# Second FFN of a two-block kernel: six pairs by seven products, squares on ScalarE, sums interleaved

## The chip, the cores and the metric

One core of a Trainium2 chip runs the whole program. The metric is the device time of one execution in microseconds, the median of three runs. Two blocks of a network, 256 tokens of width 2048, all in fp32 on single-pass matmuls.

## The reference, cut to what matters

```
def second_block(x, ..., g_ff, w_ff1, w_ff2):
    ...
    h2 = rms_norm(x, g_ff[l])
    x = x + jnp.square(jax.nn.relu(h2 @ w_ff1[l])) @ w_ff2[l]
    return x
```

`w_ff1` is 2048 x 8192, `w_ff2` 8192 x 2048; the change lies in this FFN, the second of the kernel.

## The kernel before

**Split operands.** An fp32 product is made of three matmuls: high by high, low by high, high by low, where the high part is the operand rounded to the matmul's format and the low part is the rest. The tokens' parts lie ready (`lhs_hi`, `lhs_lo`); a weight is loaded by SyncE into a ring `raw`, ScalarE copies its high part into `w_hi` (L846, L1181), VectorE subtracts to get `w_lo` (L1504, L2039). The rings `w_hi` and `w_lo` have four slots (granules of two chunks of 128 rows by 512 columns); ScalarE may fill a slot once TensorE's count `gran_used` shows the granule four earlier as used. Every engine runs its instructions in the order in which the code issues them, and semaphores alone join the engines.

**Turns.** Blocks of 512 of the 8192 hidden columns; the first two are made ahead, then seven turns (0 to 6; turns 1 to 5 are a loop, turn 6 is written out as `ffn2_last`). A turn makes two hidden blocks (16 chunks of 128 rows by two column blocks), and then multiplies the two hidden blocks of the turn before by `w_ff2`, four panels of 512 columns (`gemm`, four granules of 12 matmuls each), each added into `xres` by VectorE (`add_x`, L1942).

**Pairs.** The 16 chunks are eight pairs, u = 0 to 7. A pair is a product of a 2x2 block matrix (two token halves by two chunks) with a 2x2 block matrix of weights (two chunks by two column blocks B11, B12, B21, B22). `ordinary` makes it by eight products, 24 matmuls; `seven` by seven products (Winograd's form), 21 matmuls. The seven need sums of weights, made per pair by VectorE in `sums_seven`: T1 = B11 - B12 and T3 = B11 - B21 in one instruction of 1024 elements (L2026), T2 = B21 - T1 (L2030), T4 = B22 - T2 (L2032), with a drain (a halt until the engine's writes have landed) between them; ScalarE makes their high parts (`hi_sums`, L1190), VectorE the low ones (`lo_sums`, L2048, over the memory of the sums themselves). There are two buffers for sums, taken in turn: the sums of a pair wait on `t_used`, which TensorE raises with the last matmul of a pair, until the pair two before it (of those by seven) is done. They also need sums of the tokens ("forms" S1 to S4), made once: `s_hi`, `s_lo` for pairs 1, 3, 5, 7, and apart from them `first_hi`, `first_lo` for pair 0. In turn 0 pairs 1, 3, 5, 7 go by seven (`SEVEN`); in turns 1 to 6 pairs 0, 1, 3, 5, 7 (`FIVE`).

**Accumulators.** The sums of the products stand in bank pairs `pair0`, `pair1` and in `aux`. After pair 7 VectorE's `recombine` puts them together (L2062 to L2073): its first instruction waits on `products`, a count that the last pair raises after its first product, after S2T2 and after S3T3, empties the first bank pair and raises `evac_done`, for which the next panel on that pair waits (`bank_free`). Then relu and square: ScalarE makes relu(h / rms) into `act_f` (L1440), VectorE multiplies h / rms by it (L2428, L2435), transposes (`flip`, L2008), and GpSimd moves the 32x32 blocks by DMA; `hid_turn` (ScalarE L1155, VectorE L2001) splits them for the next turn's panels.

## Time and profile before

| | |
|---|---|
| median of 3 runs | 2571.66 us (2571.47 to 2571.77) |
| profiled execution | 2571.57 us, span 2569.9 us |
| TensorE | busy 2564.9 us, 100% of the span, 11501 matmuls, clock 1.00 |
| TensorE weight loads | 2134.8 us, 83%, beside the matmuls |
| VectorE | 2014.7 us, 78% |
| ScalarE | 1450.5 us, 56% |
| GpSimd | 538.1 us, 21% |
| HBM | 503.75 MB read, 197 GB/s over the span |

Busy is the union of an engine's instructions. A matmul's end is modelled, so for TensorE the starts count: of 512 columns they stand about 0.227 us apart.

### The profile page before, as it was taken

What the parts mean: (1) busy time and instruction counts of PE and PEld (TensorE: products, weight loads), DVE (VectorE), ACT (ScalarE), POOL (GpSimd) and SP (SyncE); (2) the same over time, 40 slices, a digit from 0 to 9 for tenths busy, and PEclk for the clock granted to TensorE, in tenths of its full rate; (3) what the DMA queues carried; (4) which work ended last, traced back from release to release, by engine and by line L of the source; (5) the groups of instructions that cost most, each with busy time, mean ns of one, the idle gap of its engine ahead of it and who ended that gap; (6) DMA issues with size and microseconds to landing.
All of it is one profiled execution on the core that took longest, in us unless ns stands there. A gap on an engine that the chain in (4) does not pass through costs nothing.

```text
span 2569.9 us, 34187 instructions
## 1 busy us (share of the span) xinstructions
PE 2564.9 (100%) x11501; PEld 2134.8 (83%) x11501; DVE 2014.7 (78%) x2102; ACT 1450.5 (56%) x1615; POOL 538.1 (21%) x1034
## 2 busy tenths in 40 slices
PE   9999999999999999999999999999999999999999
PEld 8888888888888888888888888888888888888888
DVE  6767888666988888888887655566679988998895
ACT  5546666445565555555554557774455555555553
POOL 2212221233111212222124120003322112211121
PEclk9999999999999999999999999999999999999999
DMA  8666766766688888888787655556666766666664
GB/s 274 210 206 212 216 194 211 251 215 209 214 238 240 247 243 240 246 246 242 236 280 238 210 183 195 174 190 213 222 202 215 229 207 222 200 222 207 216 218 155
DMA packets 291153, 564.76 MB, mean 220 GB/s; under 512 B 28512, under 2 KB 41872, under 8 KB 290544
## 3 DMA queue, kind: packets, MB, share of 16 engines
q1 hardware_dynamic: 247616, 502.25, 59.0%
q0 software_dynamic: 43264, 61.18, 10.6%
q8 instruction: 57, 0.93, 0.2%
q14 instruction: 40, 0.33, 0.0%
q10 hardware_dynamic: 176, 0.07, 0.0%
HBM read 503.75 MB, written 2.10 MB: 197 GB/s over the span
## 4 chain that ended last, share of the span: by engine, by line
PE 100%; DMA 0%; DVE 0%; ACTq 0%; issue 0%
PE pair L2496 23%; PE pair L2501 23%; PE pair L2505 23%; PE pair L2786 8%; PE aux L2786 6%; PE aux L2771 3%; PE aux L2768 3%; PE aux L2765 3%; PE pair L2765 1%; PE pair L2771 1%; PE pair L2768 1%; PE aux L2663 0%; PE aux L2658 0%; PE pair L2576 0%; PE pair L2583 0%; PE pair L2580 0%
## 5 line engine op out<-in xcount | busy, mean ns | idle before, releaser
L846 ACT ACTIVATE w_hi<-raw 128x1024 fp32r<-128x1024 f32 (+1 forms) x786 | 817.9, 1053 | 703.6 <-PE pair L2505 559.7
L1504 DVE TENSOR_TENSOR w_lo<-raw,w_hi 128x1024 fp32r<-128x1024 f32 (+1 forms) x788 | 937.1, 1214 | 333.6 <-ACT w_hi L846 314.9
L2496 PE MATMUL pair<-w_hi,lhs_hi 128*128 128x512 f32 x1568 | 422.5, 391 | 0.0
L2505 PE MATMUL pair<-w_lo,lhs_hi 128*128 128x512 f32 x1568 | 419.7, 389 | 0.0
L2501 PE MATMUL pair<-w_hi,lhs_lo 128*128 128x512 f32 x1568 | 419.4, 389 | 0.0
L767 POOL DMA_DIRECT2D arena<-arena x528 | 263.3, 604 | 664.6 <-DVE arena L2008 305.3
L2505 PEld LDWEIGHTS pair<-w_lo,lhs_hi 128*128 128x128 f32 x1568 | 294.0, 188 | 62.2 <-DVE w_lo L1504 1.0
L2501 PEld LDWEIGHTS pair<-w_hi,lhs_lo 128*128 128x128 f32 x1568 | 294.3, 188 | 61.7
L2496 PEld LDWEIGHTS pair<-w_hi,lhs_hi 128*128 128x128 f32 x1568 | 292.1, 188 | 59.7 <-issue 0.5
L2496 PE MATMUL pair<-w_hi,low_hi 128*128 128x512 f32 (+1 forms) x992 | 263.4, 387 | 0.0
L2501 PE MATMUL pair<-w_hi,low_lo 128*128 128x512 f32 (+1 forms) x992 | 262.0, 386 | 0.0
L2505 PE MATMUL pair<-w_lo,low_hi 128*128 128x512 f32 (+1 forms) x992 | 261.7, 385 | 0.0
L2501 PEld LDWEIGHTS pair<-w_hi,low_lo 128*128 128x128 f32 x992 | 185.7, 188 | 36.3
L2505 PEld LDWEIGHTS pair<-w_lo,low_hi 128*128 128x128 f32 x992 | 185.5, 188 | 36.3
L2496 PEld LDWEIGHTS pair<-w_hi,low_hi 128*128 128x128 f32 x992 | 185.5, 188 | 36.1
L1181 ACT ACTIVATE w_hi<-raw 128x1536 fp32r<-128x1536 f32 x74 | 110.3, 1490 | 160.3 <-PE aux L2786 93.9
L778 POOL DMA_DIRECT2D arena<-arena x256 | 125.5, 498 | 252.8 <-DVE arena L1550 182.7
L2048 DVE TENSOR_TENSOR t_lo<-t_sum,t_hi 128x1024 fp32r<-128x1024 f32 x148 | 174.7, 1218 | 1.4 <-issue 1.1
L1190 ACT ACTIVATE t_hi<-t_sum 128x1024 fp32r<-128x1024 f32 x148 | 150.5, 1051 | 26.0 <-PE aux L2786 18.2
L2039 DVE TENSOR_TENSOR w_lo<-raw,w_hi 128x1536 fp32r<-128x1536 f32 x74 | 130.1, 1758 | 33.0 <-ACT w_hi L1181 18.4
L787 POOL DMA_DIRECT2D xres<-sums x36 | 46.8, 1314 | 437.5 <-ACT sums L1200 398.7
L2768 PE MATMUL aux<-w_hi,lhs_lo 128*128 128x512 f32 x372 | 124.6, 389 | 0.0
(366 smaller groups left out, 3243.9 us busy)
## 6 DMA issues: line engine op xcount, KB each, us to landing
raw<-in_w_ff SPq DMA_DIRECT2D x128, 1024.0 KB, 5.2
raw<-in_w_in SPq DMA_DIRECT2D x118, 1024.0 KB, 5.5
raw<-in_w_ffn_down SPq DMA_DIRECT2D x44, 1024.0 KB, 5.1
raw<-in_w_ffn_gate SPq DMA_DIRECT2D x80, 512.0 KB, 6.7
raw<-in_w_ffn_up SPq DMA_DIRECT2D x80, 512.0 KB, 7.7
raw<-in_w_out SPq DMA_DIRECT2D x32, 1024.0 KB, 5.7
arena<-arena POOLq DMA_DIRECT2D x840, 32.0 KB, 4.4
xres<-sums POOLq DMA_DIRECT2D x36, 512.0 KB, 9.5
```

The lines of the kernel that those rows point to most:

```text
L767: pool.dma_start(dst[f * 32:(f + 1) * 32, a], src[a * 32:(a + 1) * 32, f]).then_inc(moved, 16)
L778: pool.dma_start(turn_t[n % 2][f * 32:(f + 1) * 32, a], turn_x[n % 2][a * 32:(a + 1) * 32, f]).then_inc(row_moved[n % 2], 16)
L846: nc.scalar.activation(w_hi[:, at.slot(p, k), :, 0:width], raw[:, at.raw_slot(p, k), 2 * h:2 * h + 2, 0:width], ACT.Copy).then_inc(hi_read ...
L1190: nc.scalar.activation(t_high[:, 2 * h:2 * h + 2], t[:, 2 * h:2 * h + 2], ACT.Copy).then_inc(t_hi_ready, 1)
L1504: v.tensor_tensor(w_lo[:, at.slot(p, k), :, 0:n], raw[:, at.raw_slot(p, k), 2 * h:2 * h + 2, 0:n], w_hi[:, at.slot(p, k), :, 0:n].bitcast( ...
L2039: v.tensor_tensor(two_slots(w_lo, at, p, k)[:, 1:4], raw[:, at.raw_slot(p, k), 1:4], two_slots(w_hi, at, p, k)[:, 1:4].bitcast(F32), ALU.s ...
L2048: v.tensor_tensor(t_low[:, 2 * h:2 * h + 2], t[:, 2 * h:2 * h + 2], t_high[:, 2 * h:2 * h + 2].bitcast(F32), ALU.subtract).then_inc(t_lo_r ...
L2496: nc.tensor.matmul(ps[:, t, 0:n], hi_t[:, ch, tok], w_hi[:, s, c, 0:n], start=(begin or start and k == 0) and c == 0, stop=False)
L2501: nc.tensor.matmul(ps[:, t, 0:n], lo_t[:, ch, tok], w_hi[:, s, c, 0:n], start=False, stop=False)
L2505: mm = nc.tensor.matmul(ps[:, t, 0:n], hi_t[:, ch, tok], w_lo[:, s, c, 0:n], start=False, stop=stop and 2 * k + c == (end or kch) - 1)
L2768: nc.tensor.matmul(bank[t, w], lhs_lo[:, ch, tok], w_hi[:, s, w, :], start=False, stop=False)
L2786: mm = nc.tensor.matmul(bank, s, t, start=fresh and first and a, stop=last and z)
```

## The change

In turns 1 to 6 pair 6 too goes by seven products (`FIVE` becomes `SIX`). It needs forms of its own (`six_hi`, `six_lo`), made in turn 0 beside those of pair 0 (now `zero_hi`, `zero_lo`) by `pair_forms`. The seven products of every pair stand in another order: S4T-block third, S2T2 after S1T1 and S3T3. In turns 1 to 6 the drains between the weight sums are replaced by waits on the sums' own semaphores (`t_sum_ready`, `t_second`), with other instructions between them. `recombine` waits there for the third count of `products`, and low parts of the next panel and a `hid_turn` stand between its first instruction and the rest. The squares are made by ScalarE in place (`relu_squares`), so VectorE no longer multiplies. The first panel down waits for each half of the hidden rows apart.

```diff
-FIVE = (0, 1, 3, 5, 7)
+SIX = (0, 1, 3, 5, 6, 7)
...
+            def relu_squares(rows):
                 for t in range(TOK):
-                    nc.scalar.activation(dst[:, t, :], src[t], ACT.Relu, scale=x_inv[:, t:t + 1])
+                    nc.scalar.activation(rows[:, t, :], rows[:, t, :], ACT.Relu, scale=x_inv[:, t:t + 1])
+                act.drain()
+                nc.scalar.activation(rows, rows, ACT.Square)
                 act.drain().then_inc(act_ready, 1)
...
+            def sum_2(at, u, i):
...
+                dve.wait_ge(t_sum_ready, sevens(i, u, SIX) * 2 + 1)
+                v.tensor_tensor(t[:, T2], raw[:, at.raw_slot(p, k), B21], t[:, T1], ALU.subtract).then_inc(t_second, 1)
+            def sum_4(at, u, i):
...
+                dve.wait_ge(t_second, i * 4 + m)
+                v.tensor_tensor(t[:, T4], raw[:, at.raw_slot(p, k), B22], t[:, T2], ALU.subtract).then_inc(t_sum_ready, 1)
...
+            def blocks_summed(at, u, i):
+                dve.wait_ge(t_sum_ready, sevens(i, u, SIX) * 2 + 2)
+                lo_blocks(at, u)
...
-                dve.wait_ge(products, i * 3 + 2)
+                dve.wait_ge(products, i * 3 + (3 if units == SIX else 2))
                 v.tensor_tensor(hid, q0[:], first_product.unsqueeze(1).broadcast_to([P, 2, N]), ALU.add)
                 dve.drain().then_inc(evac_done, 1)
+                between()
...
+                    sum_4(at, 5, n)
+                    sums_13(at, 6, n)
+                    blocks_summed(at, 5, n)
+                    lo_sums(5, n, units, (1,))
+                    sum_2(at, 6, n)
+                    low_13(6, n)
+                    sum_4(at, 6, n)
+                    blocks_summed(at, 6, n)
+                    sums_13(at, 7, n)
+                    lo_sums(6, n, units, (1,))
+                    sum_2(at, 7, n)
+                    sum_4(at, 7, n)
+                    blocks_summed(at, 7, n)
+                    lo_sums(7, n, units)
+                    recombine(at, n, 0, units, second_half)
...
-                    v.scalar_tensor_tensor(hid[:, t, :], hid[:, t, :], x_inv[:, t:t + 1],
-                                           gates[:, t, :], ALU.mult, ALU.mult)
-                dve.drain().then_inc(hid_ready, 1)
...
-                    sums_seven(nxt, 1, n + 1, False, True, lambda: lo_blocks(nxt, 0))
+                    sums_seven(nxt, 1, n + 1, SIX)
+                    lo_blocks(nxt, 0)
+                    lo_sums(1, n + 1, SIX, (0,))
                     add_x(at, 5, 3 * N)
-                    lo_sums(1, n + 1, True, (0,))
                     lo_blocks(nxt, 1)
...
-                pe.wait_ge(t_lo_ready, sevens(i, u, five) * 2 + 2)
-                mm = product(q0[:, 1, :], form(S2), sum_of(T2), True)
+                product(aux[:, 3, :], form(S4), block_of(B21), fresh).then_inc(gran_used, 2)
+                if last and not fresh:
+                    second().then_inc(products, 1)
+                if u == 0:
+                    bank_free(at, 1)
+                pe.wait_ge(t_lo_ready, sevens(i, u, units) * 2 + 1)
+                product(q1[:, 0, :], form(S1), sum_of(T1), True)
+                mm = product(q1[:, 1, :], form(S3), sum_of(T3), True)
                 if last:
                     mm.then_inc(products, 1)
...
+                if not last:
+                    second()
+                elif fresh:
+                    second().then_inc(products, 1)
+                product(aux[:, 2, :], tokens(1, c + 1), sum_of(T4), fresh).then_inc(t_used, 1)
```

VectorE in the last turn, from the low parts of pair 6 to the first instruction of the recombination, before: `t_sum_78` and `t_sum_79` are the two buffers of sums, `t_lo_76` and `t_lo_77` their low parts, `arena<-pair` the recombination.

```order
L1504 TENSOR_TENSOR w_lo<-raw,w_hi 128x1024 [waits hi_ready] x2
L2026 TENSOR_TENSOR t_sum_78<-raw 128x1024 [waits t_used,raw_loaded3]
L2030 TENSOR_TENSOR t_sum_78<-raw,t_sum_78 128x512
L2032 TENSOR_TENSOR t_sum_78<-raw,t_sum_78 128x512
L2039 TENSOR_TENSOR w_lo<-raw,w_hi 128x1536 [waits hi_ready]
L2048 TENSOR_TENSOR t_lo_76<-t_sum_78,t_hi 128x1024 [waits t_hi_ready] x2
L2001 TENSOR_TENSOR low_lo<-arena,low_hi 128x1024 [waits hid_hi_ready]
L1504 TENSOR_TENSOR w_lo<-raw,w_hi 128x1024 [waits hi_ready] x2
L2062 TENSOR_TENSOR arena<-pair,arena 128x1024 [waits products,product_copied]
```

The same place of the change, from the last low sums of pair 5:

```order
L2073 TENSOR_TENSOR t_lo_77<-t_sum_79,t_hi_80 128x1024 [waits t_hi_ready]
L2091 TENSOR_TENSOR t_sum_78<-raw,t_sum_78 128x512 [waits t_sum_ready]
L2073 TENSOR_TENSOR t_lo_76<-t_sum_78,t_hi 128x1024 [waits t_hi_ready,t_second]
L2099 TENSOR_TENSOR t_sum_78<-raw,t_sum_78 128x512 [waits t_second]
L2064 TENSOR_TENSOR w_lo<-raw,w_hi 128x1536 [waits hi_ready,t_sum_ready]
L2083 TENSOR_TENSOR t_sum_79<-raw 128x1024 [waits t_used,raw_loaded3]
L2073 TENSOR_TENSOR t_lo_76<-t_sum_78,t_hi 128x1024 [waits t_hi_ready]
L2091 TENSOR_TENSOR t_sum_79<-raw,t_sum_79 128x512 [waits t_sum_ready]
L2099 TENSOR_TENSOR t_sum_79<-raw,t_sum_79 128x512 [waits t_second]
L2064 TENSOR_TENSOR w_lo<-raw,w_hi 128x1536 [waits hi_ready,t_sum_ready]
L2073 TENSOR_TENSOR t_lo_77<-t_sum_79,t_hi_80 128x1024 [waits t_hi_ready] x2
L2123 TENSOR_TENSOR arena<-pair,arena 128x1024 [waits products,product_copied]
```

Pair 6 has sums and low blocks of its own; those of pair 7 (`t_sum_79`) begin behind the low blocks of pair 6, and the next panel's low parts and the `low_lo` of `hid_turn` no longer stand ahead of the recombination.

TensorE in pair 7 of the last turn, matmuls 7 to 18 of 21, before (`s_hi` by `w` is the S4 product, `s_hi` by `t` those of S2T2, S1T1, S3T3 in that order):

```order
L2786 MATMUL pair<-t_hi,s_hi 128x512 [waits t_lo_ready]
L2786 MATMUL pair<-t_hi,s_lo 128x512
L2786 MATMUL pair<-t_lo_76,s_hi 128x512
L2786 MATMUL aux<-w_hi,s_hi 128x512
L2786 MATMUL aux<-w_hi,s_lo 128x512
L2786 MATMUL aux<-w_lo,s_hi 128x512
L2786 MATMUL pair<-t_hi,s_hi 128x512
L2786 MATMUL pair<-t_hi,s_lo 128x512
L2786 MATMUL pair<-t_lo_76,s_hi 128x512
L2786 MATMUL pair<-t_hi,s_hi 128x512
L2786 MATMUL pair<-t_hi,s_lo 128x512
L2786 MATMUL pair<-t_lo_76,s_hi 128x512
```

And of the change, the same matmuls:

```order
L2882 MATMUL aux<-w_hi,s_hi 128x512
L2882 MATMUL aux<-w_hi,s_lo 128x512
L2882 MATMUL aux<-w_lo,s_hi 128x512
L2882 MATMUL pair<-t_hi_80,s_hi 128x512 [waits t_lo_ready]
L2882 MATMUL pair<-t_hi_80,s_lo 128x512
L2882 MATMUL pair<-t_lo_77,s_hi 128x512
L2882 MATMUL pair<-t_hi_80,s_hi 128x512
L2882 MATMUL pair<-t_hi_80,s_lo 128x512
L2882 MATMUL pair<-t_lo_77,s_hi 128x512
L2882 MATMUL pair<-t_hi_80,s_hi 128x512 [waits t_lo_ready]
L2882 MATMUL pair<-t_hi_80,s_lo 128x512
L2882 MATMUL pair<-t_lo_77,s_hi 128x512
```

The S4 product has moved to third place and S2T2 to sixth, with a wait of its own.

VectorE at the boundary from turn 0 to turn 1, from the add of the third panel, before (`t_sum_79` are pair 1's sums, the first `w_lo` pair 0's blocks, the second pair 1's):

```order
L1942 TENSOR_TENSOR xres<-xres,pair 128x2x512 [waits gran_used]
L2026 TENSOR_TENSOR t_sum_79<-raw 128x1024 [waits t_used,raw_loaded1]
L2039 TENSOR_TENSOR w_lo<-raw,w_hi 128x1536 [waits hi_ready]
L2030 TENSOR_TENSOR t_sum_79<-raw,t_sum_79 128x512
L2032 TENSOR_TENSOR t_sum_79<-raw,t_sum_79 128x512
L1942 TENSOR_TENSOR xres<-xres,pair 128x2x512 [waits gran_used]
L2048 TENSOR_TENSOR t_lo_77<-t_sum_79,t_hi_80 128x1024 [waits t_hi_ready]
L2039 TENSOR_TENSOR w_lo<-raw,w_hi 128x1536 [waits hi_ready]
L2048 TENSOR_TENSOR t_lo_77<-t_sum_79,t_hi_80 128x1024 [waits t_hi_ready]
```

And of the change:

```order
L1968 TENSOR_TENSOR xres<-xres,pair 128x2x512 [waits gran_used]
L2052 TENSOR_TENSOR t_sum_79<-raw 128x1024 [waits t_used,raw_loaded1]
L2055 TENSOR_TENSOR t_sum_79<-raw,t_sum_79 128x512
L2057 TENSOR_TENSOR t_sum_79<-raw,t_sum_79 128x512
L2064 TENSOR_TENSOR w_lo<-raw,w_hi 128x1536 [waits hi_ready]
L2073 TENSOR_TENSOR t_lo_77<-t_sum_79,t_hi_80 128x1024 [waits t_hi_ready]
L1968 TENSOR_TENSOR xres<-xres,pair 128x2x512 [waits gran_used]
L2064 TENSOR_TENSOR w_lo<-raw,w_hi 128x1536 [waits hi_ready]
L2073 TENSOR_TENSOR t_lo_77<-t_sum_79,t_hi_80 128x1024 [waits t_hi_ready]
```

Pair 0's low blocks have moved behind pair 1's T2 and T4, and the add into `xres` behind the first low sums of pair 1.

## Rows read from the trace of the kernel before

**Rows 1.** The page: its part 1, and its part 4 on the chain that ended last.
```profile
PE 2564.9 (100%) x11501; PEld 2134.8 (83%) x11501; DVE 2014.7 (78%) x2102; ACT 1450.5 (56%) x1615; POOL 538.1 (21%) x1034
...
PE 100%; DMA 0%; DVE 0%; ACTq 0%; issue 0%
```

**Rows 2.** Windows of one turn of the second FFN, all engines.
```profile
core 0: us, PE busy (x) PEld busy (x) DVE busy (x) ACT busy (x) POOL busy (x), PEclk, DMA share, GB/s
...
2103.00:2187.00 84.00, 84.00 (x372) 69.48 (x371) 75.81 (x71) 45.25 (x44) 15.67 (x32) 1.00 0.66 212
```

**Rows 3.** TensorE's timeline, pair 0 of two turns: start, us, line.
```profile
2105.80 0.39 PE L2786 MATMUL pair<-t_hi,first_hi 128*128 128x512 f32 x1
...
2108.60 0.39 PE L2786 MATMUL aux<-t_hi,lhs_hi 128*128 128x512 f32 x1
...
2189.52 0.39 PE L2786 MATMUL pair<-t_hi,first_hi 128*128 128x512 f32 x1
```

**Rows 4.** TensorE's timeline, pair 7 and the panel behind it.
```profile
2139.88 0.39 PE L2786 MATMUL aux<-w_hi,lhs_hi 128*128 128x512 f32 x1
...
2143.73 0.39 PE L2786 MATMUL pair<-t_lo,s_hi 128*128 128x512 f32 x1
...
2144.64 0.62 PE L2496 MATMUL pair<-w_hi,low_hi 128*128 128x512 f32 x2
```

**Rows 5.** VectorE's groups by form over turns 1 to 6.
```profile
L2428 DVE SCALAR_TENSOR_TENSOR arena<-arena,small 128x512 f32<-128x512 f32 x12 | 8.4, 744 | 0.0
```

**Rows 6.** VectorE's timeline, pair 5, and ScalarE's row that its sums release.
```profile
2122.71 1.22 DVE L2026 TENSOR_TENSOR t_sum<-raw 128x1024 f32<-128x1024 f32 x1
...
2124.82 0.69 DVE L2032 TENSOR_TENSOR t_sum<-raw,t_sum 128x512 f32<-128x512 f32 x1
2125.78 1.76 DVE L2039 TENSOR_TENSOR w_lo<-raw,w_hi 128x1536 fp32r<-128x1536 f32 x1 [0.26 <-issue]
2127.45 2.35 DVE L2048 TENSOR_TENSOR t_lo<-t_sum,t_hi 128x1024 fp32r<-128x1024 f32 x2
2129.72 1.22 DVE L1504 TENSOR_TENSOR w_lo<-raw,w_hi 128x1024 fp32r<-128x1024 f32 x1
...
2125.58 1.06 ACT L1190 ACTIVATE t_hi<-t_sum 128x1024 fp32r<-128x1024 f32 x1 [0.53 <-DVEq L2033]
```

**Rows 7.** VectorE's timeline at the recombination, and ScalarE's relu behind it.
```profile
2144.16 1.22 DVE L2065 TENSOR_TENSOR arena<-pair,arena 128x1024 f32<-128x1024 f32 x1 [0.40 <-PE pair L2786]
...
2148.59 2.36 DVE L1504 TENSOR_TENSOR w_lo<-raw,w_hi 128x1024 fp32r<-128x1024 f32 x2 [0.19 <-issue]
...
2148.47 1.34 ACT L1440 ACTIVATE arena<-arena,small 128x512 f32<-128x512 f32 x2 [3.66 <-DVEq L2077]
```

**Rows 8.** The timeline where TensorE waits for VectorE, in the first block.
```profile
235.06 3.49 DVE L1504 TENSOR_TENSOR w_lo<-raw,w_hi 128x1024 fp32r<-128x1024 f32 x3 [0.59 <-issue]
...
236.34 1.20 PE L2505 MATMUL pair<-w_lo,lhs_hi 128*128 128x512 f32 x4
...
237.37 0.39 PE L2496 MATMUL pair<-w_hi,lhs_hi 128*128 128x512 f32 x1
```

**Rows 9.** VectorE's timeline and TensorE's first matmul at a turn's boundary.
```profile
2181.98 1.21 DVE L1942 TENSOR_TENSOR xres<-xres,pair 128x1024 f32<-128x1024 f32 x1
2183.38 1.22 DVE L2026 TENSOR_TENSOR t_sum<-raw 128x1024 f32<-128x1024 f32 x1 [0.19 <-issue]
...
2188.36 1.22 DVE L1942 TENSOR_TENSOR xres<-xres,pair 128x1024 f32<-128x1024 f32 x1 [0.34 <-PE pair L2505]
...
2188.16 0.39 PE L2786 MATMUL aux<-w_hi,lhs_hi 128*128 128x512 f32 x1
```

**Rows 10.** VectorE's timeline, the low part of pair 0's forms, turn 0.
```profile
2003.95 0.65 DVE L2449 TENSOR_TENSOR first_lo<-first_sum,first_hi 128x512 fp32r<-128x512 f32 x1
2004.72 2.36 DVE L1504 TENSOR_TENSOR w_lo<-raw,w_hi 128x1024 fp32r<-128x1024 f32 x2
```

**Rows 11.** The window of the kernel's first 5 us.
```profile
0.00:5.00 5.00, 3.36 (x14) 3.06 (x14) 0.71 (x3) 1.28 (x1) 0.20 (x4) 1.00 0.50 139
```

331 lines of the change are left out of this document (197 added, 134 removed).

## The prediction

> **What bounds the kernel now.** I read the page first. TensorE is busy for 2564.9 of 2569.9 us, and the chain that ended last is TensorE for 100% [rows 1]. So time moves in two ways only: fewer matmuls, or TensorE made to wait where it does not wait now. The windows by turn then show one turn of the second FFN: TensorE 84.00 of 84.00 us at granted clock 1.00, VectorE 75.81, ScalarE 45.25 [rows 2]. VectorE has 8 us of slack in a turn; the question is whether the slack lies where TensorE needs it. A turn lasts 2189.52 - 2105.80 = 83.72 us [rows 3], for 369 matmuls. A pair by seven products (21 matmuls) takes 2144.64 - 2139.88 = 4.76 us, 0.2267 us each [rows 4]; by eight (24), 5.44 us. Those on the forms kept apart for pair 0 are slower: 12 in 2.80 us, 0.2333 each [rows 3].
>
> **What it removes.** In six turns (five of the loop and the last) pair 6 goes from 24 to 21 matmuls: 18 x 0.2267 = -4.08 us. Pair 6's forms also lie apart; if they cost what pair 0's cost, 12 x 0.0067 = +0.08 us a turn. Net -0.60 a turn, -3.6 us in all. This is the most that the change can give. No transfer is added, and SyncE's loads stay released by the same low parts.
>
> **What else changes hides or does not.** The squares leave VectorE: two instructions of 744 ns a turn [rows 5], as many again on another line, and some drains, about 3 us. Pair 6 by seven adds there 1.14 + 0.69 + 0.69 us of weight sums and two low parts of 1.14, and swaps two low parts of 1024 elements for one of 1536, 1.68: +4.2. VectorE is at some 77 us of 83, so no bound by its total. ScalarE gets two squares of 1024 elements a turn, about 1.06 us each by its row of that size [rows 6]; it idles nearly half the turn, so they cost nothing unless the high part behind the first square comes late. By the working of step 3 below that is ready about 18.3 us after pair 7 starts and wanted at 19.3, so it just hides; uncovered it would cost its lateness. In the eleven turns that keep four pairs by seven (ten of the first FFN, turn 0) the count that frees the bank rises with the 12th matmul of the last pair instead of the 9th: 11 x 0.2267 + 0.43 + 1.22 + 0.13 = 4.27 us into a pair of 4.76 (durations below), so this hides by 0.5.
>
> What costs is four places where TensorE will stand. I worked each forward from the last event that TensorE itself sets.
>
> **Delays used.** VectorE starts 0.43 us after the start of the matmul that it waits for (2143.73 to 2144.16) [rows 4, 7], so 0.20 after the next matmul would start. From the end of a low part to the matmul that waits for it: 235.06 + 1.22 to 236.34, 0.06 us; and the four matmuls after such a stop took 1.03 us, not 0.91, so each stop costs 0.10 to 0.12 more [rows 8]; I take 0.10. From a drain's end to another engine: 2124.82 + 0.69 to 2125.58, 0.07 [rows 6]. Instructions of 1024 elements start 1.135 us apart when nothing is between them (2127.45 to 2129.72 for two), of 1536 1.67 [rows 6]. With a drain behind, 1.40 (2181.98 to 2183.38) [rows 9]. A wait of VectorE on its own semaphore, which replaces the drains, is in no row. Below it is the start without a wait, 0.08 before the end of the instruction ahead; above, the 0.27 after T4's drain (2125.51 to 2125.78) [rows 6]. I take 0.1 between sums and 0.2 ahead of the low blocks.
>
> The Trainium skill (VectorE: DVE Perf Modes, "The DRAIN you can't avoid") says that a VectorE instruction starts only when the pipeline of the one ahead is empty, and that a semaphore costs nothing on top. The rows disagree in part: undrained neighbours overlap by 0.08 us, drained ones stand apart by up to 0.27 [rows 6]. By the page the two waits in step 1 would cost nothing, and the sum would be 6 x 0.3 = 1.8 us lower.
>
> **1. Pair 7, +1.22 us a turn.** Its sums go into the buffer that pair 5's low sums used, so they wait for pair 5's last matmul. Before, the buffer was pair 3's, free 5.44 + 4.76 + 5.44 = 15.6 us before pair 7. Now pairs 5, 6, 7 by seven follow one another, and from pair 5's end VectorE must do: start 0.20, T1/T3 of pair 7 1.135, low sums of pair 6 1.135, T2 0.69, wait 0.1, T4 0.69, wait 0.2, low blocks of pair 7 1.76, signal 0.06 = 5.97 us. TensorE needs those blocks for the first product of pair 7, when pair 6 ends, after 4.84. Stop 1.13 + 0.10. With the waits at -0.08 each and nothing for the restart it is 0.67; with 0.27 each and 0.1 more at the start, 1.57. Propagated from pair 1 with the same durations, VectorE finishes pair 6's own blocks about 0.25 us before they are wanted; I count no stop there, and 0.3 at the upper end.
>
> **2. First panel of the down projection, +0.91.** It reuses the accumulator bank pair that the first up panel filled. The add that empties it (L2062) waited for the second count of `products`, the S2T2 product, third in order; it now waits for the third count, and S2T2 is sixth of seven. The 18th matmul starts 17 x 0.2267 = 3.85 us into pair 7, the add starts at 4.28, takes 1.22 and signals at 5.57. TensorE is there at 4.76. Stop 0.81 + 0.10; 0.8 to 1.05, by what the signal takes. Behind the add on VectorE now stand the panel's first two low parts, ahead of it before; they are ready at h + 2.7 (h being the add's start) and wanted 8 matmuls into the panel, at h + 3.1, so they hide.
>
> **3. Fourth granule of that panel, +0.38.** Four instructions of 1024 elements now stand between that add and the next: h + 1.40 + 4 x 1.135 = h + 5.94. From the second add to the first low part behind the recombination is 4.43 us (2144.16 to 2148.59) [rows 7]. So the fourth granule's low part starts at h + 10.37 and signals at h + 11.65. TensorE began the panel at h + 1.29, needs the part 44 matmuls later, h + 11.26 plus 0.10. Stop 0.28 + 0.10, 0 to 0.6. (`gates_ready` comes at h + 10.3, so ScalarE's relu pair of 1.34 us [rows 7], square and high part end near h + 14: the 18.3 above.)
>
> **4. Turn boundary, +0.45.** Pair 1's T1/T3 sums start at 2183.38 where pair 0 starts on TensorE at 2188.16 [rows 9]; what stands ahead of them is unchanged. Before, pair 0's low blocks came right behind them. Now T2 and T4 come first: the blocks start 3.07 us after T1/T3 (2122.71 to 2125.78) [rows 6], at 2186.45, end at 2188.20: 0.1 late. Then the low T1/T3 sums at 2188.13, and only then the add that frees the other bank pair, which started at 2188.36 before [rows 9], now at 2189.26 to 2190.48, signal 2190.55. TensorE wants the bank for its 10th matmul at 2190.22 (13th before, at 2190.9). Stop 0.33 plus 0.10 to 0.15; 0.3 to 0.75.
>
> **Once, turn 0.** Two sets of forms are made instead of one. Their sums hide where VectorE waits for ScalarE, but a second low part with its drain (2003.95 to 2004.72, 0.77) [rows 10] stands shortly before the first boundary, where 0.14 is free: +0.6 us.
>
> **Sum.** A turn: -0.60 + 1.22 + 0.91 + 0.38 + 0.45 = +2.36. Six turns +14.2, once +0.6: +14.8 us. The profiled execution took 2571.57 us (span 2569.9 and 1.67 around it; the median of the runs is 2571.66, 0.09 more). Forecast **2586.4 us**, 0.58% slower. Lower ends together: (0.67 + 0.8 + 0 + 0.3 - 0.68) x 6 = +6.5, 2578. Upper: (1.57 + 1.05 + 0.6 + 0.75 + 0.3 - 0.52) x 6 + 1 = +23.5, 2595.
>
> **Rivals.**
> - *TensorE is not held; only its count changes*: 2571.57 - 3.6 = **2568.0**, within 0.2%, which is about what a measurement of this kernel can tell from no change (5.1 us). It decides at pair 7: the chain there must come under 4.84 us, and the add of step 2 under the 0.68 us of the last product. For it: no stop in this stage now [rows 2]. Against: the chain is 5.97 of which 5.4 are plain durations, and the add alone is 1.22. Chance 9%. Faster by over 0.2% would need more than the whole 3.6.
> - *Two of the four stops fail to appear* (a later stop absorbed by slack that an earlier one makes): +0.8 to 1.3 a turn, **2577 to 2580**. Chance 9%.
> - *VectorE falls behind as a whole*: the 0.25 us ahead of pair 6 is gone, and pairs 3, 5 and 6 stop too, +0.5 to 1 a turn more: **2592**, up to 2597. For it: 92% busy. Against: it waits for ScalarE near pair 3 and for TensorE at pair 7, so a backlog dies there. Chance 13%.
> - *The clock falls.* TensorE stood 1.64 of the first 5.00 us and the granted clock stayed 1.00 [rows 11]; no row here has the lower level, so its price is a bound: four stops a turn with 21 matmuls at half speed behind each would add 4 x 4.76 x 6 = 114 us, **2700**. The Trainium skill (TensorE: Matmul & The Clock Gate, "HAM oscillation — how this bites in real kernels") says that pauses between groups of matmuls can bring the gate to throttle; it speaks against the change, the trace so far does not show it. Chance 2%.
>
> **How the numbers follow.** The forecast, 2578 to 2595, has 67%; with the third rival's part below 2597 and the upper half of the second, 2577 to 2597 holds 80%. Slower by over 0.2% (above 2576.8): 67 + 13 + 2 + 7 = 89%. Within: 10%. Faster: 1%.
>
> **What would show it.** In the profile after: TensorE's starts inside a turn show four gaps, the weight loads wait for VectorE at pair 7 (w_lo) for about 1.1 us, at the first down panel for the add for 0.8 us, and at the boundary for the add into xres; the turn grows to about 86.1 us, with 366 matmuls. A turn of 83.1 us would prove the first rival. Wrong would be: a self-wait far from 0.1 to 0.27 us, or a different place for the longest stop.

## The result: 2600.53 us, slower by 1.1%, and the profile after

The changed kernel takes 2600.53 us (median of four runs, 2599.27 to 2602.48), the kernel before 2571.72 us beside it; the ratio is 1.0111, interval 1.0094 to 1.0129. The direction was right; the size was not: +28.8 us against +14.8 forecast. That is 5.5 us above the forecast's upper end of 2595, and 3.5 above the 2597 up to which the prediction gave 80%.

The page of the changed kernel, part 1 and the chain that ended last, against [rows 1]:

```profile
PE 2571.8 (99%) x11483; PEld 2129.8 (82%) x11483; DVE 2022.5 (78%) x2104; ACT 1470.9 (57%) x1636; POOL 536.4 (21%) x1034
...
PE 87%; DVE 6%; DVEq 2%; DMA 2%; issue 2%; POOL 1%; ACT 0%; SPq 0%; ACTq 0%; POOLq 0%
```

The 18 matmuls are gone. TensorE, 100% of the chain before, is 87% now, and there is something in it that the prediction never priced: DMA, issue and GpSimd. The span is 2597.9 us, the granted clock 0.999 over it. The clock rival is out at its price of 2700 us, but the mean hides one fall, which the windows around turn 4's start show (length, then busy us of PE, PEld, DVE, ACT, POOL, then granted clock, DMA share, GB/s):

```profile
2284.00:2288.20 4.20, 0.43 (x2) 0.01 (x1) 3.73 (x5) 3.04 (x3) 0.00 (x0) 1.00 0.03 10
2288.90:2292.30 3.40, 3.40 (x10) 2.61 (x9) 3.14 (x3) 0.37 (x1) 0.00 (x0) 0.50 0.84 275
2292.30:2295.70 3.40, 3.40 (x17) 2.78 (x16) 3.40 (x4) 1.64 (x2) 0.00 (x0) 1.00 0.68 188
```

TensorE stands, starts again at 2288.23, and from 2288.91 on it runs for 3.41 us at half the clock (1.2 GHz), its matmuls starting 0.427 us apart instead of 0.227. The mean is 0.998 or 0.999 in all four executions, 1.000 in those of the kernel before.

TensorE's waits in turns 1 to 6 of the changed kernel (line waited at, releaser: us in total, times, longest):

```profile
PE aux L2882 <- DVE w_lo L2064: 12.7, 11, 3.8
PE pair L2592 <- DVEq L2124: 5.2, 6, 0.9
PE pair L2592 <- DVE last_lo L2027: 1.7, 1, 1.7
PE pair L2601 <- DVE w_lo L1530: 0.3, 1, 0.3
```

and its timeline in turn 3: ahead of pair 7, of the first panel, and of turn 4's pair 0.

```profile
2234.36 0.50 PE L2882 MATMUL aux<-w_hi,lhs_hi 128*128 128x512 f32 x1 [0.89 <-DVE w_lo L2064]
...
2240.28 1.17 PE L2592 MATMUL pair<-w_hi,low_hi 128*128 128x512 f32 x4 [0.86 <-DVEq L2124]
...
2288.23 0.50 PE L2882 MATMUL aux<-w_hi,lhs_hi 128*128 128x512 f32 x1 [3.80 <-DVE w_lo L2064]
```

The first two stops stand where steps 1 and 2 put them. The third is, in this turn, eight times what step 4 gave it. The waits shown are smaller than the gaps (0.89 us where pair 7 starts 1.13 too late), so I measured stops by starts: from one pair's first matmul to the next pair's, less 4.76 us (a pair by seven) or 5.44 (by eight); a panel granule 2.72; a panel stage 43.52. By that the kernel before stands 0.6 us in turns 1 to 6, the changed one 31.0, and 0.4 more in turn 0:

| us, six turns | predicted | measured |
|---|---|---|
| ahead of pair 7, and ahead of the first panel with the restart (steps 1, 2, slower forms) | 13.3 | 14.5 |
| fourth granule (step 3) | 2.3 | 2.1 |
| ahead of the next pair 0, and inside pair 0 (step 4; turn 0) | 3.3 | 12.5, of which 0.5 stood before and 1.2 are the fallen clock |
| end of the last turn | 0 | 1.9, of which 0.1 stood before |
| turn 0, pair 7 and first granule | 0 | 0.4 |

The pair-0 row of turns 1 to 5 is uneven: 2.02, 0.15, 3.96, 0.91 and 0.44 us ahead of pair 0. Inside pair 0 it is even, 0.52 to 0.54 us in turns 1, 2, 3 and 5, but for the 1.76 of turn 4, where the clock fell; the difference is the 1.2 us of the table. The chain of waits names what stands there; its longest pieces between turn 3's first panel and turn 4 (start, us, what):

```profile
2251.68 1.25 DVE arena L2034
2253.00 3.64 issue
2256.64 6.57 POOL arena L770 x14
2263.95 5.58 DMA arena<-arena
...
2286.42 1.77 DVE w_lo L2064
```

L2034 is `flip`. The second flip of a turn writes the buffer from which GpSimd moves the first flip's blocks, and so waits until those transfers have landed. VectorE's timeline over the same stretch (recombination, first flip, second flip, pair 0's sums and low blocks):

```profile
2238.78 1.22 DVE L2123 TENSOR_TENSOR arena<-pair,arena 128x1024 f32<-128x1024 f32 x1 [2.19 <-PE pair L2882]
2240.20 2.36 DVE L1530 TENSOR_TENSOR w_lo<-raw,w_hi 128x1024 fp32r<-128x1024 f32 x2 [0.20 <-issue]
2242.48 1.22 DVE L2027 TENSOR_TENSOR low_lo<-arena,low_hi 128x1024 fp32r<-128x1024 f32 x1
2243.61 1.22 DVE L1530 TENSOR_TENSOR w_lo<-raw,w_hi 128x1024 fp32r<-128x1024 f32 x1
2244.75 1.22 DVE L2127 TENSOR_TENSOR arena<-pair,arena 128x1024 f32<-128x1024 f32 x1
...
2251.68 1.25 DVE L2034 STREAM_TRANSPOSE arena<-arena 128x1024 f32<-128x1024 f32 x1
...
2269.55 1.25 DVE L2034 STREAM_TRANSPOSE arena<-arena 128x1024 f32<-128x1024 f32 x1 [4.52 <-DMA arena<-arena]
2270.72 1.18 DVE L1968 TENSOR_TENSOR xres<-xres,pair 128x1024 f32<-128x1024 f32 x1
...
2274.38 1.22 DVE L2052 TENSOR_TENSOR t_sum<-raw 128x1024 f32<-128x1024 f32 x1
...
2286.42 1.76 DVE L2064 TENSOR_TENSOR w_lo<-raw,w_hi 128x1536 fp32r<-128x1536 f32 x1 [0.27 <-issue]
```

and the kernel before, turn 2, its two flips and pair 0's low blocks:

```profile
2152.47 1.25 DVE L2008 STREAM_TRANSPOSE arena<-arena 128x1024 f32<-128x1024 f32 x1 [0.20 <-issue]
...
2170.24 1.25 DVE L2008 STREAM_TRANSPOSE arena<-arena 128x1024 f32<-128x1024 f32 x1 [0.20 <-issue]
...
2184.88 1.76 DVE L2039 TENSOR_TENSOR w_lo<-raw,w_hi 128x1536 fp32r<-128x1536 f32 x1 [0.28 <-issue]
```

Against the first panel (2144.64 before [rows 4], 2240.28 after) the first flip starts 7.83 us behind it before, 11.40 after; the second would then start 17.77 us after the first before, 13.35 after, because it now stands ahead of an add of x and VectorE's second pair of multiplies is gone from between. The transfers let it start 14.06 us after the first at the earliest (14.06 to 16.06 in four of these turns, 17.87 in turn 3). So it waits in every later turn, 2.58, 0.71, 4.52, 1.46 and 0.90 us in turns 1 to 5. Take 0.56, 0.56, 0.56, 0.55 and 0.46 from these and the uneven stops stand there: beyond a slack of half a microsecond TensorE pays each wait one for one.

GpSimd's timeline, the first flip's move in turns 2 and 3 of the changed kernel (of the second, the row holds seven of the sixteen transfers) and in turn 3 of the kernel before:

```profile
2167.14 7.81 POOL L770 DMA_DIRECT2D arena<-arena  x16 [34.03 <-DVE arena L2034]
...
2256.64 3.42 POOL L770 DMA_DIRECT2D arena<-arena  x7 [37.13 <-issue]
```
```profile
2241.16 7.84 POOL L767 DMA_DIRECT2D arena<-arena  x16 [28.50 <-issue]
```

The first flip's move begins 1.86 us after the flip starts; in turn 3, in both kernels, 4.96 us after it, with nothing shown that it waits for. Before, that cost one wait of 0.94 us at the second flip and TensorE nothing.

### The profile page after: what moved, and what is told of

It is laid out like the page before. It is cut to its first block, busy times and chain, and to the rows that moved or that the text cites. A ratio compares the mean times of both kernels' runs of the same rounds, so it can differ in the third digit from the quotient of the medians.

```text
span 2597.9 us, 34272 instructions
## 1 busy us (share of the span) xinstructions
PE 2571.8 (99%) x11483; PEld 2129.8 (82%) x11483; DVE 2022.5 (78%) x2104; ACT 1470.9 (57%) x1636; POOL 536.4 (21%) x1034
## 4 chain that ended last, share of the span: by engine, by line
PE 87%; DVE 6%; DVEq 2%; DMA 2%; issue 2%; POOL 1%; ACT 0%; SPq 0%; ACTq 0%; POOLq 0%
PE pair L2592 19%; PE pair L2601 19%; PE pair L2597 19%; PE pair L2882 8%; PE aux L2882 6%; PE aux L2861 3%; PE aux L2864 3%; PE aux L2867 3%; POOL arena L770 1%; DMA arena<-arena 1%; PE pair L2867 1%; PE pair L2864 1%; PE pair L2861 1%; DVE w_lo L1530 1%; DVEq L1969 1%
## 5 line engine op out<-in xcount | busy, mean ns | idle before, releaser
L849 ACT ACTIVATE w_hi<-raw 128x1024 fp32r<-128x1024 f32 (+1 forms) x774 | 802.7, 1053 | 669.7 <-PE pair L2601 559.2
L1530 DVE TENSOR_TENSOR w_lo<-raw,w_hi 128x1024 fp32r<-128x1024 f32 (+1 forms) x776 | 922.6, 1215 | 330.3 <-ACT w_hi L849 310.9
L1193 ACT ACTIVATE t_hi<-t_sum 128x1024 fp32r<-128x1024 f32 x160 | 164.2, 1054 | 89.1 <-PE aux L2882 40.6
L2073 DVE TENSOR_TENSOR t_lo<-t_sum,t_hi 128x1024 fp32r<-128x1024 f32 x160 | 190.5, 1220 | 5.7 <-ACT t_hi L1193 5.0
L1184 ACT ACTIVATE w_hi<-raw 128x1536 fp32r<-128x1536 f32 x80 | 119.0, 1488 | 116.0 <-PE aux L2882 52.7
L2064 DVE TENSOR_TENSOR w_lo<-raw,w_hi 128x1536 fp32r<-128x1536 f32 x80 | 140.6, 1758 | 32.0 <-ACT w_hi L1184 18.4
L2861 PE MATMUL aux<-w_hi,lhs_hi 128*128 128x512 f32 x336 | 112.5, 389 | 0.0
```

Of the source, the lines that this page charges most:

```text
L849: nc.scalar.activation(w_hi[:, at.slot(p, k), :, 0:width], raw[:, at.raw_slot(p, k), 2 * h:2 * h + 2, 0:width], ACT.Copy).then_inc(hi_read ...
L1193: nc.scalar.activation(t_high[:, 2 * h:2 * h + 2], t[:, 2 * h:2 * h + 2], ACT.Copy).then_inc(t_hi_ready, 1)
L1530: v.tensor_tensor(w_lo[:, at.slot(p, k), :, 0:n], raw[:, at.raw_slot(p, k), 2 * h:2 * h + 2, 0:n], w_hi[:, at.slot(p, k), :, 0:n].bitcast( ...
L2064: v.tensor_tensor(two_slots(w_lo, at, p, k)[:, 1:4], raw[:, at.raw_slot(p, k), 1:4], two_slots(w_hi, at, p, k)[:, 1:4].bitcast(F32), ALU.s ...
L2073: v.tensor_tensor(t_low[:, 2 * h:2 * h + 2], t[:, 2 * h:2 * h + 2], t_high[:, 2 * h:2 * h + 2].bitcast(F32), ALU.subtract).then_inc(t_lo_r ...
L2861: nc.tensor.matmul(bank[t, w], lhs_hi[:, ch, tok], w_hi[:, s, w, :], start=c == 0 and (u == 0 or (units == SIX and u == 2 and (t, w) == (1 ...
```

## The experiments

Theory: three latenesses add up against one slack at the turn's end (the late first flip, the second flip's wait for transfers, the new order of the boundary), and the cause of the first is that VectorE has no time left in the stage of the eight pairs. Main rival: each place has a price of its own. Stops below are over all turns, measured as above; the changed kernel's are 31.4 us in all.

**The second flip later.**
```diff
-                dve.wait_ge(act_ready, b + 4)
-                flip(b + (3 + T_FF2), by_chunk(hid), n_split=1)
+                if last:
+                    dve.wait_ge(act_ready, b + 4)
+                    flip(b + (3 + T_FF2), by_chunk(hid), n_split=1)
                 add_x(at, 3, N)
...
                     lo(at, 5, 0, 2)
+                    dve.wait_ge(act_ready, b + 4)
+                    flip(b + (3 + T_FF2), by_chunk(hid), n_split=1)
                     sums_seven(nxt, 0, n + 1, SIX)
```


> The changed kernel, with the second flip of each turn but the last (VectorE, arena, L2034) moved from ahead of the fourth granule's add to behind the first half of chunk 5's low parts, where the first flip's transfers should have landed. The last turn keeps its order. Theory A (the second flip waits for the move of the first; VectorE stands 0.7 to 4.5 us there, and low parts for the next turn's first pair come late): the stops of TensorE ahead of the next turn's pair 0, 8.3 us in six turns in the trace of the changed kernel, and those at pair 0 beyond 0.08, 3.7 us, shrink to what the sums themselves cost, 0.4 to 0.5 a turn; the time falls by 7 to 9 us, to about 2592. The 1.9 us at the end of the last turn stays. Rival B (VectorE is simply late as a whole after the recombination, and the flip's wait only shows its slack): the boundary stops stay within 2 us of what they are, 2599 to 2601. Rival C (the move of the second flip is now late in turn, and the panels that wait for it stop TensorE instead): the boundary stops go, and as much stands at the third or fourth panel or at the first pairs.

2597.65 us (ratio 1.0085 to 1.0116). No flip waits for a transfer in turns 1 to 5, and the unevenness is gone: 1.10 to 1.20 us at each of their boundaries. But all of them stand: the boundaries fell by 1.6 us, pair 0 by 1.2, which is the clock: in this trace it does not fall. Theory A, as I put it, had forgotten that the flip's own 1.25 us now stands behind a low part that TensorE's panels pace (the row ahead of it waits 1.49 us for ScalarE), where nothing covers it; that reading is taken from this one timeline and was not tested by itself.

**One row exchanged: the add of x ahead of the second flip.**
```diff
-                dve.wait_ge(act_ready, b + 4)
-                flip(b + (3 + T_FF2), by_chunk(hid), n_split=1)
                 add_x(at, 3, N)
+                dve.wait_ge(act_ready, b + 4)
+                flip(b + (3 + T_FF2), by_chunk(hid), n_split=1)
```


> The changed kernel, with one row exchanged on VectorE in every turn: the fourth granule's add of x ahead of the second flip again, as in the kernel before, so that the 1.2 us of the add lie inside the flip's wait for the first flip's transfers. Nothing else. Theory A (the boundary's stops are the sum of three latenesses against one slack of 1.55 us: the start of the next turn's pair 0 sums, which the wait for the transfers puts later; the 1.87 us by which the new order puts pair 0's low blocks behind pair 1's other sums; and 0.34 us that the panels themselves are late): the add covers 1.2 us of each wait, so every boundary's stop falls by up to 1.2 us and none below about 0.2 to 0.4; 8.3 us over six turns become 3 to 5, the last turn's end 1.9 becomes about 0.8, and the time falls by 4 to 6 us against 2600.5, to 2594 to 2597. The turn whose transfers start 3 us late keeps a stop of 2.5 to 3. Rival B (the wait for the transfers is slack that another row uses up): no change, 2599 to 2601. Rival C (placing it later only moves the wait to ScalarE's high parts, as the run with the flip behind chunk 5 did): even stops of 1.1 us at each boundary, 2597 to 2598.

2593.63 us, just under theory A's range: 6.9 us for one row. The add lies inside the wait; boundary stops 0.15, 0.15, 2.26, 0.13 and 0.23 us in turns 1 to 5, the last turn's end 0.12. The turn with the late move keeps its stop, as expected, and the 3.41 us at half the clock behind it.

**The boundary's order of before.**
```diff
...
-                    sums_seven(nxt, 1, n + 1, SIX)
-                    lo_blocks(nxt, 0)
-                    lo_sums(1, n + 1, SIX, (0,))
-                    add_x(at, 5, 3 * N)
+                    sums_seven(nxt, 1, n + 1, SIX, between=lambda: lo_blocks(nxt, 0))
+                    add_x(at, 5, 3 * N)
+                    lo_sums(1, n + 1, SIX, (0,))
```


> The changed kernel, with the order of VectorE at the turn's boundary as in the kernel before: the low parts of pair 0's blocks between pair 1's first and second weight sums, and the last add of x ahead of pair 1's low sums. Theory A (of the stops at the boundary, only the 0.45 us a turn that the prediction put on this order come from it; the larger and uneven rest comes from the second flip's wait for its transfer): 2 to 4 us off, 2596 to 2598, and the uneven part, with its largest stop of 3 to 4 us in one turn, stays. Rival B (the order of these rows is the whole of the boundary's cost): 8 us or more off, 2590 to 2592, and no stop over 0.6 us at any boundary.

2593.24 us: 7.3 us, nearer to rival B's price than to A's. But the flips still wait (9.4 us in six turns), and its timeline shows one boundary stop where they wait longest:

```profile
DVE arena L2034 <- DMA arena<-arena: 9.4, 6, 4.3
```

2.17 us in turn 3, none in the others. So neither theory: alone, the order and the wait each cost little as long as the slack holds them, together what their sum exceeds it by. The clock does not fall in this trace. Pair 0's low blocks end 42.00 us behind the first panel before (TensorE wants them at 43.5), 44.1 to 47.9 after. From pair 0's first sums to the end of its blocks it is 13.81 us there (2274.38 to 2288.18) and 12.37 before: the order accounts for 1.44 us (1.87 in my expectations was too much), the transfer wait for the rest.

**The boundary's order alone, on the kernel before** (the same edit backwards).

> The kernel before, five pairs by seven, with the order of VectorE at the turn's boundary alone as in the changed kernel: pair 0's low blocks behind pair 1's second and fourth sums, pair 1's first low sums ahead of the last add of x. Theory A (pair 0's low blocks end 1.55 us before TensorE wants them in the kernel before, and the new order puts them 1.87 us later; the last add, which frees the bank that pair 0 asks for, comes later too): TensorE stops 0.3 to 0.5 us ahead of pair 0 and 0.3 to 0.5 us inside it, each turn; 3 to 6 us, 2575 to 2578. Rival B (the whole boundary loss of the changed kernel, 12 us, lies in this order): 2582 or more. Rival C (the slack holds it): within 1 us of 2571.7.

2574.13 us, ratio 1.0007 (0.9998 to 1.0016): between theory A and rival C, and by the times alone not told from no change. In its trace the turns are 0.26 us longer (0.13 ahead of pair 0, 0.13 inside), the total in its profile 1.5 us. The order that is worth 7.3 us in the changed kernel costs 1.5 in this trace, where the first flip comes early: the slack holds most of it.

**A wait filled.** VectorE idles 2.19 us ahead of the recombination; a low part that stood behind its first add goes there.
```diff
                     lo_sums(7, n, units)
+                    lo(at, 2, 0, 1)
                     recombine(at, n, 0, units, second_half)
...
-                    lo(at, 2, 0, 2)
+                    lo(at, 2, 1, 2)
                     hid_turn(b + 1, 4)
```


> The changed kernel, with the first of the granules' low parts (128x1024, 1.2 us) moved from inside the recombination to ahead of it, into the 2.19 us in which VectorE waits for the third count of products. Nothing else. Theory A (the first flip is 3.6 us later against the panels than before, because three low parts and the add of a hidden half stand inside the recombination while VectorE idles ahead of it): the recombination's rest, the first flip, its transfers and the second flip all come 1.1 to 1.2 us earlier; the bank stop at the first panel, which hangs on the count, stays at 1.15; the fourth granule's 0.34 goes; the boundary's stops fall by up to 1.2 each, the last turn's end by about 1; together 5 to 8 us off, 2592.5 to 2595.5. Rival B (the moved row delays the add that frees the bank): the stop at the first panel grows towards 2.3 a turn and eats the gain, within 2 us of 2600.5.

2593.26 us, theory A: the first flip comes 1.15 us earlier, the fourth granule's stop is gone (2.1 to 0.03), the boundaries fall by 2.9, the end by 1.0, the stop at the first panel stays, and so does the clock's fall behind turn 3, where 3.10 us still stand.

**The last pair's S2T2 fourth, the recombination at the second count.**
```diff
-                if last and not fresh:
+                if last:
                     second()
...
-                elif fresh:
-                    second().then_inc(products, 1)
...
-                dve.wait_ge(products, i * 3 + (3 if units == SIX else 2))
+                dve.wait_ge(products, i * 3 + 2)
```


> The changed kernel, with the last pair's S2T2 product fourth again as in the kernel before (ahead of S1T1 and S3T3), so that the recombination may start at the second count of products. The products are the same. Theory A (the late third count is what starts the recombination late, and TensorE then waits for the bank at the first panel and for the low halves at the fourth granule): the stop at the first panel falls from 1.15 + 0.12 us a turn to 0.3 or less, the one at the fourth granule from 0.34 to 0.1 or less, and, the recombination being 0.8 us earlier, the first flip and its move are earlier too; together 7 to 10 us off, 2590 to 2593. S2T2 asks for the low parts of pair 7's second half earlier than now, so up to 0.25 us a turn of this may come back at pair 7 itself. Rival B (the recombination is late because VectorE is still in pair 7's sums, whatever the count): under 3 us off, the bank stop stays over 0.8 a turn, and VectorE shows no wait for the pair's product at L2123.

2593.90 us, 0.9 above theory A's range and far from rival B. The stop at the first panel falls from 1.28 to 0.36 us a turn, which is S2T2 waiting for its own low part; the fourth granule keeps 0.1 to 0.4. In its trace the clock is at half for 6.83 us behind turn 3's stop of 4.04, and pair 0 there stands 2.2 us longer than in the other turns.

**Pair 6's low sums ahead of pair 7's first sums.**
```diff
-                    sums_13(at, 7, n)
                     lo_sums(6, n, units, (1,))
+                    sums_13(at, 7, n)
```


> The changed kernel, with the low parts of pair 6's second sums taken ahead of pair 7's first two sums instead of behind them. Theory A (TensorE's wait ahead of pair 7 is the end of a chain from pair 5's end through pair 6's and pair 7's sums, and what stands in this chain sets it, operation by operation): the row that is moved up releases pair 6 sooner and puts pair 7's first sums 1.2 us later, so what decides is which of the two pairs ends last; the low sums of pair 6 no longer stand behind 1.3 us of other work, pair 6 ends earlier, and pair 7's chain starts from where VectorE is; 2 to 4 us off, 2596 to 2598, stop ahead of pair 6's second half gone from 1.13 to 0.5 to 0.6. Rival B (VectorE is busy without a gap through these sums, so that any order ends at the same time): within 1 us of the changed kernel, the 1.13 only moved from one pair to the other.

2596.02 us, at the lower end of theory A's 2596 to 2598, its five runs spread from 2593.88 to 2599.34; the stop ahead of pair 7 goes from 1.13 to 0.64, 3.1 us in six turns.

**All but the first together** (the edits of the runs above that put a row back or fill a wait).

> The changed kernel with five places put back or filled: S2T2 of the last pair fourth, pair 6's low sums ahead of pair 7's first sums, the boundary's order of before, the second flip behind the add, and the first low part in VectorE's wait ahead of the recombination. The six pairs by seven, the forms and the squares on ScalarE stay. Theory A (what remains is the price of three pairs by seven in a row, which no order on VectorE takes away, against 0.60 us a turn saved): stops of about 0.9 to 1.1 a turn at pairs 6 and 7, under 0.3 at the boundaries but in the turn whose transfers start late, 0.4 in turn 0: 6 times 1.0 to 1.3, plus 1 to 2, less 3.6, from 2571.7: 2574 to 2578. Rival B (the sixth pair pays once the waits of the turn's tail are gone): below 2571. Rival C (VectorE has no room for the sixth pair's sums in any order; what is taken from one place comes back at another): still 2585 or more.

2580.80 us, ratio 1.0033 (1.0021 to 1.0046): 19.7 us of the 28.8 are back. Alone the five edits took off 4.5 to 7.3 us each, 32.6 in all; they overlap, as latenesses against one slack do. What is left is above theory A's range by 3 us: 12.3 us of stops, of which 1.5 a turn stand ahead of pairs 6 and 7 and of the panel and 1.1 in pair 0 of the turn behind the late move; the rest is in small pieces. The clock does not fall in its trace. The window over its eight pairs in turn 3, then that of the changed kernel in turn 3, then that of the kernel before in turn 2:

```profile
2193.00:2233.00 40.00, 39.37 (x171) 31.45 (x170) 38.77 (x35) 26.24 (x25) 7.82 (x16) 1.00 0.67 218
```
```profile
2198.10:2240.20 42.10, 40.38 (x174) 32.35 (x174) 37.77 (x34) 25.84 (x24) 7.81 (x16) 1.00 0.65 212
```
```profile
2104.50:2144.60 40.10, 40.10 (x178) 33.16 (x177) 37.92 (x34) 25.40 (x24) 7.83 (x16) 1.00 0.69 222
```

VectorE is busy for 38.77 of 40.00 us, where it was busy for 37.92 of 40.10 with five pairs. It idles 1.2 us of the stage. The changed kernel still had a gap there, the 2.19 us ahead of the recombination, into which one low part has gone here; so its late first flip is not for want of VectorE's time in this stage, as the theory had it, but comes from what stands behind that wait.

**A dose of VectorE's work less** (to the five together: half of a hidden half's low parts left out in turns 1 to 6).
```diff
...
                     sum_4(at, 3, n)
-                    hid_turn(b)
+                    hid_turn(b, half=True)
```


> The kernel with the five places put back or filled, and from turn 1 on half of the low parts of a hidden half left out (the add of VectorE at L2027 that stands between pair 3's fourth sum and its blocks: 128x512 instead of 128x1024, 1.22 us to about 0.69; the second half of those low parts stays that of turn 0). Nothing else changes, on no other engine. Theory A (in the stage of the eight pairs VectorE works without a gap, and what it has to do there is what TensorE waits for at pairs 6 and 7): 0.5 us earlier at each row behind it, so the stops of pairs 6 and 7 fall from 1.5 to about 1.0 a turn; 3.0 to 3.5 us less over six turns than the kernel with the five places, 2577 to 2578. Rival B (the chain is held by TensorE's release of the sums' buffers, which VectorE awaits): no change, 2580 to 2581.5.

2577.52 us, 3.3 us less, theory A: stops fall by 3.9 us in six turns, 0.65 for each turn's 0.53 us of work. Those ahead of pairs 2 to 6 are gone, that ahead of pair 7 is 0.6 to 0.8. So the stops that are left once the five places are put back are VectorE's time.

**Runs of two pairs by seven instead of three** (pair 4 by seven, pair 5 by eight, with the five places put back; cut to the choice of the pairs, the sums and copies follow it).
```diff
-SIX = (0, 1, 3, 5, 6, 7)
+SIX = (0, 1, 3, 4, 6, 7)
```


> The kernel with the five places put back or filled, and besides pair 4 by seven and pair 5 by eight (the forms of pair 4 take the place of those of pair 5 in turn 0), so that the six pairs by seven of a turn stand in runs of two, 0 and 1, 3 and 4, 6 and 7, and none in a run of three. The same number of products, sums, forms and copies in every later turn; turn 0 makes one more set of forms. Theory A (the price of the sixth pair is the position: the chain of sums has to restart behind each pair, 5.97 us against TensorE's 4.84, and only a third pair in a row shows it): stops at pairs 6 and 7 fall from 1.5 to under 0.4 a turn and nothing comes at pairs 3 and 4; 5 to 7 us less than the kernel with five places put back, 2574 to 2576. Rival B (the price is VectorE's work between the turn's start and the first panel, which TensorE's 39.5 us can just not hide, wherever the pairs stand): stops appear at pair 4 or stay at pair 7, 1.0 to 2.5 a turn in all, 2579 to 2586.

2592.83 us, 12 us worse than with five places put back. The stop ahead of pair 4 is 1.75 us a turn, that ahead of pair 7 0.67; turn 0, with one more set of forms, ends 2.2 later. Rival B in kind; in size it is past B's range, and part of that is my own order on ScalarE, which puts a high half of sums ahead of pair 4's blocks. TensorE's and VectorE's rows there:

```profile
2134.08 0.50 PE L2889 MATMUL aux<-w_hi,lhs_hi 128*128 128x512 f32 x1 [1.53 <-ACT w_hi L849]
...
2132.26 1.76 DVE L2068 TENSOR_TENSOR w_lo<-raw,w_hi 128x1536 fp32r<-128x1536 f32 x1 [1.12 <-ACT w_hi L1184]
```

So this run doesn't settle by itself whether the position of the pairs matters; the run before it does better.

**Four weight sums a turn made by GpSimd** (with the five places put back).
```diff
+                nc.gpsimd.tensor_tensor(t[:, T2], raw[:, r, B21], t[:, T1], ALU.subtract).then_inc(t_second, 1)
+                pool.wait_ge(t_second, n * 4 + m)
+                nc.gpsimd.tensor_tensor(t[:, T4], raw[:, r, B22], t[:, T2], ALU.subtract).then_inc(t_sum_ready, 1)
```


> The kernel with the five places put back or filled, and besides the second and fourth weight sums of pairs 6 and 7 (four of 128x512 a turn, 0.69 us each on VectorE) made by GpSimd, between its moves; the rest of VectorE's order stays. Theory A (VectorE's time through the run of three pairs is what TensorE waits for: 2.8 us of sums and 0.6 us of waits between them leave it): pairs 6 and 7 are ready 1 to 3 us earlier, their stops of 1.5 us a turn fall under 0.5, 2572 to 2575. Rival B (GpSimd's sums, whose duration no trace here shows, are so much slower that the low parts of T2 and T4 wait for them: a stop at pair 7 that grows by twice the difference): 2583 or more. Rival C (the two engines hinder each other where they run together: VectorE's low parts beside GpSimd's sums are longer than 1.14 us for 128x1024): stops stay at 1 to 1.5, 2578 to 2582.

2603.91 us: rivals B and C together, and a third thing that none of the theories held. The stop ahead of pair 7 is 3.0 us a turn, that ahead of pair 6 0.8. Then, from turn 2 on, pair 7 runs 3.41 us at half the clock:

```profile
2150.50:2153.90 3.40, 3.40 (x10) 2.62 (x9) 1.35 (x2) 2.26 (x3) 0.00 (x0) 0.50 0.83 280
```

By the starts, pair 7 ends 1.6 to 1.8 us late in these five turns and 0.13 in turn 1, where the clock stays at 1.00 behind the same stop; so some 8 of the 23 us that this run is slower than the five together are the clock, and the rest stands ahead of pairs 6 and 7. GpSimd's two sums of pairs 6 and 7, and VectorE's low parts beside them:

```profile
2222.77 2.74 POOL L842 TENSOR_TENSOR t_sum<-raw,t_sum 128x512 f32<-128x512 f32 x1 [1.49 <-DVE t_sum L2107]
2225.59 2.15 POOL L844 TENSOR_TENSOR t_sum<-raw,t_sum 128x512 f32<-128x512 f32 x1
2232.84 1.30 POOL L842 TENSOR_TENSOR t_sum<-raw,t_sum 128x512 f32<-128x512 f32 x1 [5.10 <-DVE t_sum L2107]
2234.22 1.29 POOL L844 TENSOR_TENSOR t_sum<-raw,t_sum 128x512 f32<-128x512 f32 x1
```
```profile
2224.27 4.55 DVE L2097 TENSOR_TENSOR t_lo<-t_sum,t_hi 128x1024 fp32r<-128x1024 f32 x2
...
2234.27 2.32 DVE L2097 TENSOR_TENSOR t_lo<-t_sum,t_hi 128x1024 fp32r<-128x1024 f32 x1 [1.51 <-POOL t_sum L842]
```

GpSimd needs 1.30 us where VectorE needs 0.69, and while it runs VectorE's 1.22 us low part takes 2.32. The Trainium skill (SBUF — State Buffer, "Who interferes with whom") says that a VectorE instruction with two inputs in that memory contends with a GpSimd instruction that reads it, and that such contention is an exclusive lock; the trace agrees, 2.32 being about 1.22 with most of a GpSimd sum in front of it.

**The squares alone, on the kernel before** (the four multiplies of a turn off VectorE, `relu_squares` on ScalarE).

> The kernel before, five pairs by seven, with the squares alone as in the changed kernel: ScalarE takes max(x, 0) and its square in place (two 128x512 rows and one of 128x1024 for each half), VectorE's twelve multiplies of 744 ns a turn and a half go, the flips read the squares. Theory A (the multiplies were off the path: VectorE waits for ScalarE's high parts behind them in any case, and ScalarE's added 1.06 us for each half stand ahead of high parts that the panels pace): within 1 us of before, 2571 to 2573, boundary and bank stops unchanged. Rival B (the three low and high parts behind ScalarE's longer rows come late, and part of the changed kernel's loss at the fourth granule and the first flip comes from here): 2574 or more, with stops at the fourth to sixth granule. Rival C (VectorE gains time that reaches the boundary): 2570 or less.

2573.43 us, ratio 1.0003 (0.9994 to 1.0012): theory A within the measurement, and neither rival B nor C by the trace. In turns 1 to 5 no stop comes or goes. Its trace has one new wait, once, at the end of the last turn:

```profile
PE pair L2489 <- DVE last_lo L2002: 1.5, 1, 1.5
```

The last move there takes 17.9 us from flip to low part, 16.6 before; in the changed kernel, 17.9 too. There the move starts 4.27 us behind its flip instead of 2.93, released by a low half that now stands behind the add of x; with the two rows exchanged it starts at 2.93 again and takes 16.5. Here it starts at 2.93 and lands late all the same, and why is open.

## Why the prediction was right in direction and wrong in size

- **What it removes** held: 18 matmuls fewer, at 4.76 us for a pair by seven; by the measure of stops used here, the turn without them would be 0.6 us shorter.
- **Steps 1 and 2** held in place and nearly in size: 14.5 us against 13.3. The chain from pair 5's end stops TensorE 1.13 us ahead of pair 7 and the third count holds the first panel, each turn; the runs on S2T2 and on pair 6's low sums moved these stops, by about 0.9 and 0.5 us a turn. The waits of VectorE on itself show as 0.19 us ahead of the low blocks; I had taken 0.2.
- **Step 3** held: 2.1 us against 2.3.
- **Step 4 failed**, and with it the prediction by its own test, "a different place for the longest stop"; the sentence is "what stands ahead of them is unchanged". Two things ahead of pair 1's sums had changed: the second flip had been moved ahead of an add of x, 1.2 us earlier, and the recombination, with `second_half` inside, had pushed the first flip 3.6 us later. I had this lateness in hand (step 3 works it out to the fourth granule) and stopped following it there. The flips depend on each other through transfers that take 14.06 us or more; the distance between them shrank from 17.77 to 13.35 us, and the second flip waits 0.7 to 4.5 us, of which all but about half a microsecond a turn went to TensorE at the boundary. The places cost 12.0 us against 3.3, 1.2 of them by the clock; turn 0's share was near (0.78 against 0.6), with no run on its cause. What TensorE waits for ahead of pair 0 is that pair's low blocks, not the add into xres that the prediction named as the sign. That it is the wait, and not the order that I had priced, the one-for-one stops and the exchanged row show; that order and wait share one slack, the run with the old boundary and the one on the kernel before. The order by itself, priced at 0.45 us a turn, costs 0.26 there.
- **The end of the last turn**, 1.8 us more, is again a move: the last one starts 1.34 us later behind its flip, and the low half behind it comes late for the last panels. The exchanged row, which takes the add of x out of that path, leaves 0.12 of it. The prediction put this at nothing.
- **Turn 0** stops 0.43 us where I said that the bank's count "hides by 0.5". In the first FFN's ten turns it does hide: the last of them ends 0.06 us later than before. In turn 0 the count was not the point: ScalarE makes the second granule's high part behind the product's copy now, and VectorE's add stands behind that (a wait of 0.87 us for `w_hi`).
- **The clock**, the rival at 2%, came in small: one fall of 3.41 us behind the longest stop, at 1.2 us. Its price was put at 4.76 us a fall, as a bound, and its premise was misread: [rows 11] show 1.00 for the kernel's first 5 us, but that trace has no clock record before 9.2 us, and there the same instruction takes nearly twice as long for eight matmuls as later:

```profile
5.83 1.97 PE L2528 MATMUL aux<-con,xres 128*128 128x128 f32 x8
...
12.91 1.04 PE L2528 MATMUL aux<-con,xres 128*128 128x128 f32 x8
```

So the lower level did stand in the rows of the kernel before, and [rows 11] say nothing of what a stop does to the clock.

- **"VectorE falls behind as a whole"**, the third rival at 13%, was nearest in time, not in mechanism. In the changed kernel pairs 3, 5 and 6 do not stop, and VectorE waits 2.19 us ahead of the recombination, so a backlog does die there, as the prediction had held against this rival. What comes late is what the code put behind that wait: of the first flip's 3.57 us, 0.61 are the later start of the recombination and the rest the 4.5 us of other work (three low parts and a hidden half) inside it, less the multiplies that are gone; a row moved back into the wait brought 1.15 us of it. Once the five places are mended the rival's stops do appear, 0.3 to 0.4 us a turn at pairs 3, 5 and 6, and there the dose run shows that VectorE's work sets them.
- **What stays open**: the stage between the two FFNs, which the change does not touch, ends 1.1 us later in the trace of the changed kernel, and 0.1 to 2.7 us later in those of the experiments; the late move of turn 3; and what decides whether the clock falls behind a stop.

No version beats the kernel before. The best of the six-pair kernels that compute everything is 0.33% slower; 0.60 us a turn can be gained, and in the orders tried here the sixth pair's sums cost more than that, on an engine that is busy for 38.8 of the 40.0 us of that stage.

## What to carry to other kernels

When a row comes late, follow it until it meets a wait that hides it, not until the first place where it shows: here the same 3.6 us cost 0.3 us at a panel and up to 4 at a flip that waits for transfers. Two instructions on one engine that are joined by a transfer have a least distance; an edit that moves either changes the distance, so compare it with the transfer's time. And read an engine's slack in the stage where its work is added, not over the turn: VectorE had 8 us free in a turn and 2 in the stage. The same holds for the granted clock: a mean of 0.999 hid a stretch at half speed, and in the run with sums on GpSimd five of them looked like stops.

## What the runs showed of the hardware

- GpSimd and VectorE hinder each other in both directions: a subtract of 128x512 on GpSimd takes 1.30 us alone and up to 2.74 beside VectorE's, and VectorE's subtract of 128x1024 goes from 1.22 to 2.32 us.
- A restart of TensorE after a stop costs 0.10 to 0.12 us more than the wait shows, at pairs and at panels, as taken from [rows 8].
- TensorE's clock can fall behind a single stop of a few microseconds. Behind turn 3's stop the granted clock went to 0.50 (1.2 GHz) for 3.41 us after 3.96 us (the changed kernel), 3.64, 3.10 and 2.27 us (pair 6's low sums, the filled wait, the exchanged row) and for 6.83 us after 4.04 us (S2T2 fourth). It stayed at 1.00 behind 2.17 us (the boundary's old order) and behind the changed kernel's 2.02 us. Of the six stops of 3.0 us in the run with sums on GpSimd, the first had no fall behind it and the other five had one.
- One move in a loop of five turns starts 3.1 us late on GpSimd, in the same turn in every kernel looked at, with "issue" as its only releaser.
